# Products of queries and sequence states in column groups, new states in row groups, in a hybrid decoder step

## What was changed

The products of queries and states become a job of their own (oe, roe), token-major: 32 query columns (four sequences) are the weights, and a state is what moves, into 32 output partitions; four such products stand in four column groups, and two rounds of them cover the eight states. ScalarE copies the result, of which only the rows of a sequence's own tokens are wanted, to a new tile EO, and a product with a matrix of ones (OWN) adds the wanted rows to the head's output, 32 tokens at a time. For the new states the masked keys have four blocks in place of eight: sequences 0 to 3 and 4 to 7 are taken by rows 0 to 31 and 32 to 63 of the contraction, in alternate matmuls that write two banks, so both banks of a pair are begun before the first of them.

```diff
-        jobs += [f"kt{h}", f"kv{h}_0", f"o{h}_0", f"o{h}_1", f"kv{h}_1"] + [f"kvs{h}_{i}" for i in range(4)]
+        jobs += [f"oe{h}", f"kt{h}", f"kv{h}_0", f"o{h}_0", f"o{h}_1", f"kv{h}_1"] + [f"kvs{h}_{i}" for i in range(4)]
...
-        jobs += [f"rqk{h}", f"rkt{h}", f"rkv{h}_0", f"ro{h}", f"rkv{h}_1", f"rkvs{h}_0", f"rkvs{h}_1"]
+        jobs += [f"rqk{h}", f"rkt{h}", f"roe{h}", f"rkv{h}_0", f"ro{h}", f"rkv{h}_1", f"rkvs{h}_0", f"rkvs{h}_1"]
...
+                    take(f"oe{h}", l, EO[:], (0, 2 * DV)).then_inc(freed(f"oe{h}", l), 1)
+                    signal(eo_ready)
...
-                            e = 2 * i + j
+                            e = 2 * (i // 2) + 4 * (i % 2) + j
...
-                    V.tensor_tensor(KTMM[:], KTM[0:64, 2:3, :].broadcast_to([64, NS, DK]),
-                                    SEL.unsqueeze(2).broadcast_to([64, NS, DK]), ALU.mult).then_inc(ktmm_ready, 1)
+                    V.tensor_tensor(KTMM[:], KTM[0:64, 2:3, :].broadcast_to([64, 4, DK]),
+                                    SEL.unsqueeze(2).broadcast_to([64, 4, DK]), ALU.mult).then_inc(ktmm_ready, 1)
...
+            def by_sequence(name, l, q, state, width):
+                b = begin(name, l)
+                for r in range(2):
+                    for j in range(4):
+                        op = mm(b[32 * j:32 * j + 32, width * r:width * r + width], q[:, SEQ + 32 * r:SEQ + 32 * r + 32],
+                                state[:, 4 * r + j, :], True, True)
+                op.then_inc(job_done, 1)
+
+            def own_rows(b, c, m):
+                for r in range(2):
+                    op = more(b[:, SEQ + 32 * r:SEQ + 32 * r + 32], EO[:, r, c:c + m], OWN)
+                return op
...
+                    reach(f"oe{h}", l)
+                    pe.wait_ge(qk_ready, l * 64 + 16 * h + 16)
+                    pe.wait_ge(state_in, l * 64 + 16 * (h + 1))
+                    by_sequence(f"oe{h}", l, QP[:, 1, :], ST, DV)
...
-                        for e in range(NS):
-                            tok = slice(SEQ + TS * e, SEQ + TS * e + TS)
-                            op = more(b[:, tok], ST[:, e, c:c + m], QP[:, 1, tok])
-                        op.then_inc(job_done, 1)
+                        own_rows(b, c, m).then_inc(job_done, 1)
...
-                    for i in range(4):
-                        reach(f"kvs{h}_{i}", l)
-                        b = begin(f"kvs{h}_{i}", l)
+                    for i in range(2):
+                        pair = [f"kvs{h}_{2 * i + half}" for half in range(2)]
+                        reach(pair[1], l)
+                        b = [begin(name, l) for name in pair]
                         for j in range(2):
-                            op = mm(b[0:DK, DV * j:DV * j + DV], KTMM[:, 2 * i + j, :], VTM[0:64, 2, v0:v0 + DV], True, True)
-                        op.then_inc(job_done, 1)
+                            for half in range(2):
+                                r = slice(32 * half, 32 * half + 32)
+                                op = mm(b[half][0:DK, DV * j:DV * j + DV], KTMM[r, 2 * i + j, :], VTM[r, 2, v0:v0 + DV], True, True)
+                                if j:
+                                    op.then_inc(job_done, 1)
```

More of the change, by code:

```diff
@@ L251, in build @@
         Z = new("Z", [P, 48, T], f32)
-        CST = new("CST", [P, 216], f32)
+        CST = new("CST", [P, 244], f32)
         PAR = new("PAR", [P, 608], f32)
@@ L262, in build @@
         H0 = new("H0", [P, 6, 8], f32)
+        EO = new("EO", [P, 2, DV], f32)
         assert spot[0] <= nc.sbuf_usable_end, (spot[0], nc.sbuf_usable_end)
@@ L267, in build @@
         RIND = CST[:, 156:172].rearrange("p (t h) -> p t h", h=4)
-        SEL = CST[0:64, 172:180]
-        PICK = CST[:, 180:216]
+        SEL = CST[0:64, 172:176]
+        PICK = CST[:, 176:212]
+        OWN = CST[:, 212:244]
         BLK = T * 4
@@ L293, in build @@
         KTM = at("KTM", [P, 3, DK], f32, m_at + 34816)
-        KTMM = at("KTMM", [64, NS, DK], f32, m_at + 35968)
+        KTMM = at("KTMM", [64, 4, DK], f32, m_at + 35968)
         GM = at("GM", [P, 8, 192], u8, m_at + 39040)
@@ L318, in build @@
         RKT = at("RKT", [P, 3, DR], f32, z_at + 20 * BLK)
-        RKM = at("RKM", [64, NS, DR], f32, z_at + 22 * BLK)
+        RKM = at("RKM", [64, 4, DR], f32, z_at + 22 * BLK)
         RQE = at("RQE", [P, 2, T], f32, z_at + 30 * BLK)
@@ L379, in build @@
         ktmm_ready = sem("ktmm_ready")
+        eo_ready = sem("eo_ready")
         s1_ready = sem("s1_ready")
@@ L815, in ret @@
                     signal(ktm_ready)
+                    take(f"roe{h}", l, EO[:, :, 0:DR], (0, 2 * DR)).then_inc(freed(f"roe{h}", l), 1)
+                    signal(eo_ready)
                     take(f"rkv{h}_0", l, RST[:, h, 8, :], (0, DR)).then_inc(freed(f"rkv{h}_0", l), 1)
@@ L1231, in ret @@
                     dve.wait_ge(ktm_ready, l * 8 + h + 5)
-                    V.tensor_tensor(RKM[:], RKT[0:64, 2:3, :].broadcast_to([64, NS, DR]),
-                                    SEL.unsqueeze(2).broadcast_to([64, NS, DR]), ALU.mult).then_inc(ktmm_ready, 1)
+                    V.tensor_tensor(RKM[:], RKT[0:64, 2:3, :].broadcast_to([64, 4, DR]),
+                                    SEL.unsqueeze(2).broadcast_to([64, 4, DR]), ALU.mult).then_inc(ktmm_ready, 1)
                     g = math.exp(128 * math.log1p(-2.0 ** (-5 - h))), math.exp(TS * math.log1p(-2.0 ** (-5 - h)))
@@ L1478, in gla @@
                             turn(f"lco{k}", l, [(b[0:27, 128 * j:128 * j + 128], LCO[:, 4 * k + j, :]) for j in range(4 - 2 * k)])
+                    reach(f"oe{h}", l)
+                    pe.wait_ge(qk_ready, l * 64 + 16 * h + 16)
+                    pe.wait_ge(state_in, l * 64 + 16 * (h + 1))
+                    by_sequence(f"oe{h}", l, QP[:, 1, :], ST, DV)
                     reach(f"kt{h}", l)
-                    pe.wait_ge(qk_ready, l * 64 + 16 * h + 16)
                     b = bank(f"kt{h}", l)
@@ L1494, in gla @@
                             pe.wait_ge(s1_ready, l * 8 + h + 1)
-                            pe.wait_ge(state_in, l * 64 + 16 * (h + 1))
+                            pe.wait_ge(eo_ready, l * 8 + h + 1)
                         b = begin(f"o{h}_{i}", l)[r0:r0 + m]
@@ L1577, in ret @@
                     turn(f"rkt{h}", l, [(b[0:n, DR * t:DR * t + DR], k[:, tok]) for t, (tok, n) in enumerate(tiles)])
+                    reach(f"roe{h}", l)
+                    pe.wait_ge(att_ready, l * 8 + h + 5)
+                    by_sequence(f"roe{h}", l, RQE[:, s, :], RST[:, h], DR)
                     reach(f"rkv{h}_0", l)
@@ L1584, in ret @@
                     reach(f"ro{h}", l)
-                    pe.wait_ge(att_ready, l * 8 + h + 5)
                     pe.wait_ge(s1_ready, l * 8 + h + 5)
+                    pe.wait_ge(eo_ready, l * 8 + h + 5)
                     b = begin(f"ro{h}", l)
@@ L1591, in ret @@
                     mm(b[:, 256:320], RVT[2][:, v], RAT[0:64, s, 256:320], True, True)
[L1592 to L1595, removed]
+                    own_rows(b, 0, DR).then_inc(job_done, 1)
                     reach(f"rkv{h}_1", l)
@@ L1599, in ret @@
                     pe.wait_ge(ktmm_ready, l * 8 + h + 5)
[L1600 to L1605, removed]
+                    pair = [f"rkvs{h}_{half}" for half in range(2)]
+                    reach(pair[1], l)
+                    b = [begin(name, l) for name in pair]
+                    for j in range(4):
+                        for half in range(2):
+                            r = slice(32 * half, 32 * half + 32)
+                            op = mm(b[half][:, DR * j:DR * j + DR], RKM[r, j, :], RVT[2][r, v], True, True)
+                            if j == 3:
+                                op.then_inc(job_done, 1)
                 reach("rhs", l)
@@ L1709, in constants @@
     import numpy as np
-    cst = np.zeros((P, 216), np.float32)
+    cst = np.zeros((P, 244), np.float32)
     cst[:, 0:128] = np.eye(P)
@@ L1718, in constants @@
     for r in range(64):
-        cst[r, 172 + r // TS] = 1.0
+        cst[r, 172 + r // TS % 4] = 1.0
     for j in range(4):
         for r in range(9):
-            cst[32 * j + r, 180 + 9 * j + r] = 1.0
+            cst[32 * j + r, 176 + 9 * j + r] = 1.0
+        for r in range(TS):
+            cst[40 * j + r, 212 + 8 * j + r] = 1.0
     keep = np.ones((P, T), np.float32)
```

## The computation

```python
def step(S, inp):        # GLA, one chunk; for a sample sequence the chunk is its 8 tokens
    ...
    o = jnp.einsum('bhts,bhsv->bhtv', att, vc) + jnp.einsum('bhtd,bhdv->bhtv', qc * jnp.exp(b), S)
    b_last = b[:, :, -1:, :]
    S = jnp.exp(b_last[:, :, 0, :])[..., None] * S + jnp.einsum('bhsd,bhsv->bhdv', kc * jnp.exp(b_last - b), vc)
    return S, o
```

## Where the time went without the edit

| what | value |
|---|---|
| median of 3 runs | 3592.59 us (3590.41 to 3602.22) |
| the profiled execution: time, span | 3594.24 us, 3592.4 us |
| TensorE matmuls busy | 3395.9 us (95%) |
| VectorE busy | 1949.0 us (54%) |
| ScalarE busy | 1416.7 us (39%) |
| share of TensorE in the chain that ended last | 87% |
| granted TensorE clock, 290 to 310 us and 310 to 330 us (the stretch of the first GLA head's jobs) | 1.00 and 0.91 |

### One profiled run, no edit

How to read it: one execution, slowest core, us unless ns; L and a number is a source line. 1 busy time by engine, 2 the same in 40 slices (tenths; PEclk the granted TensorE clock), 3 DMA queues, 4 the chain that set the end, 5 groups by cost and what they waited for, 6 DMA issues and landing times.

```text
span 3592.4 us, 58237 instructions
## 1 busy us (share of the span) xinstructions
PE 3395.9 (95%) x23936; PEld 3133.6 (87%) x23936; DVE 1949.0 (54%) x3745; ACT 1416.7 (39%) x2432; POOL 145.1 (4%) x189
## 2 busy tenths in 40 slices
PE   6899999898999999999998999998989999999998
PEld 2578887787999999999998999888889999999997
DVE  1445543547655455544556555546576646664664
ACT  0344332424433334333335543343354434443443
POOL 2000010002000000000001000101100000000001
PEclk8799999998999999999999999999999999999999
DMA  9766666753777776777763443334334444444443
GB/s 318 242 223 211 204 195 203 240 155 96 236 232 235 232 235 228 231 233 235 231 226 125 126 132 105 116 112 153 111 120 150 151 150 150 147 153 151 149 141 115
DMA packets 484122, 646.39 MB, mean 180 GB/s; under 512 B 25743, under 2 KB 427515, under 8 KB 483529
## 3 DMA queue, kind: packets, MB, share of 16 engines
q1 hardware_dynamic: 473472, 608.51, 52.4%
q0 software_dynamic: 10384, 34.16, 3.3%
HBM read 628.09 MB, written 14.49 MB: 179 GB/s over the span
## 4 chain that ended last, share of the span: by engine, by line
PE 87%; DMA 4%; DVE 4%; issue 2%; ACT 2%; DVEq 1%; ACTq 0%; POOL 0%; SPq 0%; POOLq 0%
PE PS L1338 84%; DMA RAW<-in_w_ada 4%; PE PS L1342 2%; PE PS L1355 1%; DVE WLO L914 1%; DVEq L905 1%; ACT WHI L625 0%; DVE CY L1100 0%; DMA RAW<-in_w_in 0%; ACTq L616 0%; DMA KEEP<-in_k_keep 0%; POOL SQ L514 0%; DVE QP L1120 0%; DVEq L928 0%; ACTq L613 0%
## 5 line engine op out<-in xcount | busy, mean ns | idle before, releaser
L914 DVE TENSOR_TENSOR WLO<-RAW,WHI 128x512 fp32r<-128x512 f32 x1584 | 1057.8, 690 | 1061.7 <-ACT WHI L625 1041.4
L625 ACT ACTIVATE WHI<-RAW 128x512 fp32r<-128x512 f32 x1584 | 977.2, 629 | 1446.9 <-PE PS L1338 1163.3
L1338 PE MATMUL PS<-HH,WHI 128*128 128x320 f32 (+1 forms) x4384 | 1394.9, 318 | 62.2 <-DVE WLO L914 30.2
L1338 PE MATMUL PS<-HL,WHI 128*128 128x320 f32 (+1 forms) x4384 | 1370.2, 313 | 0.0
L1338 PE MATMUL PS<-HH,WLO 128*128 128x320 f32 (+1 forms) x4384 | 1369.4, 312 | 0.0
L1338 PEld LDWEIGHTS PS<-HH,WHI 128*128 128x128 f32 (+1 forms) x4384 | 829.8, 189 | 126.1 <-issue 81.0
L1338 PEld LDWEIGHTS PS<-HL,WHI 128*128 128x128 f32 (+1 forms) x4384 | 830.0, 189 | 0.0
L1338 PEld LDWEIGHTS PS<-HH,WLO 128*128 128x128 f32 (+1 forms) x4384 | 829.1, 189 | 0.0
L1338 PE MATMUL PS<-MH,WHI 128*128 128x320 f32 x1920 | 610.3, 318 | 41.2 <-DVEq L928 23.6
L1338 PE MATMUL PS<-ML,WHI 128*128 128x320 f32 x1920 | 601.2, 313 | 0.0
L1338 PE MATMUL PS<-MH,WLO 128*128 128x320 f32 x1920 | 601.2, 313 | 0.0
(11 more groups left out here) (271 smaller groups left out, 1805.1 us busy)
## 6 DMA issues: line engine op xcount, KB each, us to landing
RAW<-in_w_ada SPq DMA_DIRECT2D x384, 512.0 KB, 4.6
RAW<-in_ffn_w_up SPq DMA_DIRECT2D x352, 512.0 KB, 3.5
RAW<-in_ffn_w_down SPq DMA_DIRECT2D x176, 512.0 KB, 3.6
RAW<-in_w_in SPq DMA_DIRECT2D x160, 512.0 KB, 3.6
RAW<-in_w_out SPq DMA_DIRECT2D x64, 512.0 KB, 3.5
RAW<-in_w_in SPq DMA_DIRECT2D x32, 384.0 KB, 3.4
ST<-in_state_gla POOLq DMA_DIRECT2D x8, 576.0 KB, 6.9
out_gla_s<-ST POOLq DMA_DIRECT2D x8, 576.0 KB, 4.2
```

Source lines behind the costliest of these rows:

```text
L625: A(WHI[:, g % 4], RAW[:, u % 4, c % 4:c % 4 + 2, :], ACT.Copy).then_inc(hi_ready, 1)
L914: V.tensor_tensor(WLO[:, g % 4], RAW[:, u % 4, c % 4:c % 4 + 2, :], WHI[:, g % 4].bitcast(f32), ALU.subtract).then_inc(split_ready, 1)
L1338: return nc.tensor.matmul(out, w, x, start=start, stop=stop)
```

## Forecast, written ahead of the run

TensorE was taken to bound the kernel where the change acts. 8 x (1.35 + 0.3) for GLA plus 8 x (1.2 + 0.4) for retention made 26 us, taken as 23 us: 3569 us, 8 times in 10 between 3554 and 3587.

## Timing with the edit

The kernel now needs 1.3% less time.

The changed kernel takes 3544.89 us (median of 4 runs, 3537.94 to 3547.34) against 3591.5 us for the kernel before (4 runs, 3584.66 to 3602.22): a ratio of 0.9868, 95% interval 0.9851 to 0.9884, or 47 us less. The forecast was 3569 us, between 3554 and 3587. The direction was right and the gain about twice what was forecast.

What follows compares the result with a forecast made beforehand.

Steps and rivals of the forecast that it cites:

- TensorE bounds the mixers: Where the change acts, TensorE is 95% busy and 87% of the last-ending chain; work taken out moves the weight stream forward.
- The query part: Queries times states in column groups, with picking back: gains 1.35 us per GLA head and about 1.2 us per retention head.
- The retention block: Retention's column-group products, estimated at 0.55 us, sit mostly in the 0.89 us TensorE idles before the state product.
- The new states: State products in two row groups: 0.3 us less per GLA head, 0.4 us less per retention head.
- the term for the clock: The clock's dip to 0.91 around the GLA head may shrink, giving some us more.
- The losses that were set against the gain: In layer 0 the weight loads and the wait for a bank give some of the gain back; no separate size.
- The bank wait: In GLA the second pair needs a bank VectorE frees after two of eight additions; TensorE waits about 1 us.
- The way to the slower side: Row groups don't overlap, adding about 0.8 us per GLA head; column groups overlap poorly: 3603 us; slower by over 0.3%: 0.06.

## Afterwards

### Why the prediction was right in its direction and wrong in its size

The main cause of the 47 us has two halves of unlike kind. About 28 us of TensorE work were taken out of its program, and about 18 us came from TensorE's clock, which in the kernel before fell to half in or behind the products of queries and states in 13 of the 16 heads, and now falls there in none (it falls behind the new states of four GLA heads instead). The clock half is shown by itself: with the old products left in place and only their moving columns widened from 8 to 64, so that they took as long as before, the kernel went from 3588.96 to 3571.97 us (ratio 0.9946, interval 0.9931 to 0.9961), and the granted clock went from 0.94 to 0.96 up to 1.00 in the mixer stretches, the four stretches of the program in which the two layers do GLA and retention. Why products with few moving columns bring the clock down is not shown.

1. It was forecast that TensorE bounds the mixers, so that what leaves its program moves the end. That was right. The 52.3 us that the four mixer stretches lost in the profiled executions contain the whole 48.6 us between the two spans; the feed-forward parts take the same time as before (between the mixers of the two layers 1281.9 us then and 1281.5 us now).

2. The query part was sized well: 1.35 us per GLA head and 1.2 us per retention head were forecast, and the first heads in the traces give, as the old products less the new block less the picking of the wanted rows, 2.90 - 0.79 - 0.90 = 1.21 us in GLA, and as the old products less the picking 1.81 - 0.47 = 1.34 us in retention. Four column groups do run side by side: 16 records of 192 columns take 0.86 us, each of them some 0.32 us long. The retention block cost nothing, since it fits into the time in which TensorE had waited ahead of the product of keys and values. With the queries changed alone the kernel took 3548.68 us, 40 us less, these 20 us of work and about 20 us of the clock.

3. The new states were sized a little too large in GLA and too small in retention. In GLA the two row groups overlap, but a pair took 0.89 us where about 0.7 us was forecast, and the second pair waits 0.91 us for VectorE to free its bank, where about 1 us was forecast, so that 0.13 us per head is left of a forecast 0.3 us. In retention 0.89 us per head was gained, where 0.4 us was forecast: sixteen records that took 2.05 us take 1.16 us. That is 4 us more over eight heads. With the new states changed alone the kernel took 3583.09 us, 6 us less.

   The Trainium skill's page "TensorE: Matmul & The Clock Gate", in Part 3 on packing small matmuls, has matmuls of different row groups or column groups run at the same time in the array; the trace agrees, with 1.16 us for the sixteen records that took 2.05 us.

4. The step that failed is the term for the clock. The prediction said that the dip of the clock to 0.91 around the GLA head "may shrink, some us more", set it against losses of the same size, and then took 3 us off the sum of 26 us. The dips were worth about 18 us: in the profiled execution they stood at the products of all eight GLA heads and of five of the eight retention heads, and the prediction looked at GLA alone. They could have been read from before: in the four mixer stretches the granted clock was 0.95, 0.94, 0.95 and 0.96, and 222.5 x 0.05 + 84.6 x 0.06 + 194.1 x 0.05 + 81.3 x 0.04 = 29 us of full speed were lost in them. The widened products won back 27.6 us of that in the profiled executions (582.5 to 554.9 us), one of the longer executions of before against the shortest of theirs, and 14 to 25 us in the timed runs.

   The Trainium skill's page "TensorE: Matmul & The Clock Gate", in Part 1 on the clock gate, has the clock depend on how busy TensorE has been of late. By the records TensorE was busy all through the eight-column products, and the clock fell in or behind them all the same; with 64 columns in the same time it did not. The busy time in the profile does not tell the two kernels apart (212.95 of 222.5 us in the first stretch before, 202.04 of 211.6 us with the products widened).

5. The losses that were set against the gain did not grow beyond what the heads already show. TensorE's waits for the weights of the conditioning in GLA of layer 0 went from 5.5 to 4.1 us. The bank wait is 3.7 us in GLA of each layer, and it is counted in the 0.13 us per head.

6. The way to the slower side, row and column groups that do not overlap, did not come: both overlap.

### What to carry to other kernels

In this kernel a block of matmuls that loaded 128 weight columns to move eight cost twice: its own time, and the clock of the dense work behind it. Before sizing a change of such a block, read the granted clock of every stretch that has one and multiply the missing share by the stretch's length. Here a swap of the operands, so that the wide side moves, mended both; moving 64 columns in the same time mended the clock alone. The reading of one profiled execution is rough, since executions of one kernel differ: with the 64 columns the gain was 27.6 us in the profiles and 17 us by the medians.

### What was not expected of the hardware

- A product that loads 128 weight columns, of 96 or 128 rows, takes nearly as long with 8 columns moved as with 64: 16 records in 1.95 and in 2.00 us.

- The new states in row groups seem to cost GLA some clock. In four of the eight GLA heads of the changed kernel the clock falls right behind them, with their wait of 0.91 us. TensorE's timeline in the second head:

```profile
387.08 0.89 PE L1345 MATMUL PS<-VTM,KTMM 32*96 32x192 f32 x8 [0.91 <-DVE ST L1084]
...
388.50 0.47 PE L1345 MATMUL PS<-HH,WHI 128*128 128x320 f32 x1
388.77 0.47 PE L1345 MATMUL PS<-HL,WHI 128*128 128x320 f32 x1
```

The changed kernel's GLA stretches have clocks of 0.98 and 0.99 and take 208.1 and 181.3 us. With the new states put back as they were and the queries left changed, no head has a dip, the clock is 1.00 in both stretches, and they take 206.4 and 180.3 us:

```profile
304.10:510.50 206.40, 197.41 (x1540) 170.13 (x1539) 113.95 (x264) 80.98 (x164) 7.48 (x12) 1.00 0.67 211
...
2079.90:2260.20 180.30, 171.63 (x1208) 161.36 (x1207) 113.34 (x261) 80.18 (x161) 8.01 (x12) 1.00 0.42 121
```

So in GLA the new states in row groups may lose more than the 0.13 us per head that they gain. By the medians all the new states together bring 3.8 us (3548.68 to 3544.89 us), where the rows give 8 us of work. The stretches are read from one profiled execution of each kernel, and their difference of 2.7 us is below what the timed runs tell apart; whether the wait or the row groups bring the clock down was not tried.
